# Softmax reciprocals by transfers: whole banks copied, one row of sums spread over 128 partitions, broadcast back from memory

## The chip, the cores and the metric

One Trainium2 chip, all 8 cores; each core runs the same program on its own share of the batch and no core waits for another. The metric is the device time of one execution on the slowest core, in microseconds. Engines: PE (TensorE, matmuls), ACT (ScalarE, functions by table), DVE (VectorE), POOL (GpSimd), SP (SyncE, which only issues DMAs here).

## The reference

One step of a two-layer backbone over 1536 tokens a core (three groups g = 0, 1, 2 of 512). A layer is: modulated RMSNorm, one input projection, four mixers side by side, an output projection with a gated residual, RMSNorm, a squared-ReLU MLP with a gated residual. The mixers are differential attention, grouped-query attention, latent (MLA) attention, and a bidirectional complex SSM with a GLU. What matters here is the attention's end:

```python
s = jnp.einsum('bqhgd,bkhd->bhgqk', qblk, kf)
p = jax.nn.softmax(s, axis=-1)
return jnp.einsum('bhgqk,bkhd->bqhgd', p, vf)
...
o = rmsnorm(o1 - lam * o2, p['diff_subln_g']) * (1.0 - lam_init)
```

The kernel takes exp of the scores without a division, multiplies with V, and divides the result by the sum of the exponentials at the end.

## The kernel before, in words

Each layer has one long attention stage in which the attention and the SSM run interleaved. It is about 310 us of each layer.

**Units.** The attention is cut into 24 units a layer (`UNITS`). A unit is two heads ("even" and "odd") of one token group. A unit of g = 0 or 1 has 12 steps, one for each 128 keys; a unit of g = 2 has 2. After every second long unit there is a short one. There are 208 steps (`STEPS`). A step is: `score` (PE, L1458, two matmuls of 512 columns into one of two pairs of PSUM banks), `exp` (ACT, L1492, 128x1024 into `pT`), `pv` (PE, L1479, two matmuls, even and odd half, into two of the three banks 4, 5, 6). V has 64 columns of values beside 64 columns of ones, so the even bank holds the result in partitions 0 to 63 and the sum of exponentials, repeated 64 times, in 64 to 127; the odd bank the other way round. `obank(u, i)` gives the bank; of the next unit the even half finds the third bank, and the odd half must wait until the first bank was copied out.

**A unit's end.** `ce` (even bank) and `co` (odd bank) on DVE (L1600, L1601) copy halves of banks, 64 partitions each: values to `Ob`, sums to `Db`, lined up. Then ACT takes Ln (`ral`) and Exp with scale -1 (`rae`) of `Db` (128x512, line L1501, which is that of all of ACT's small functions), and POOL multiplies `Ob` and `Db` (`un`, L1698). `Ob` and `Db` have two buffers, by u % 2, so the copies of unit u + 2 wait for `un` of u. The differential heads then go through `dif`, `dsq` (DVE), `dsum` (PE), `drl`, `dre` (ACT), `dout` (DVE).

**The SSM.** Eight group pairs gp, each in both directions d: `S` (PE, L1545) from parameters that SP loads (`prm`, two tiles, gp % 2), `T` (DVE), `W` (POOL, L1703), `scan` (DVE, L1650), `HT` (DVE), `HP` (POOL), `y` (PE, L1553 and L1558), `ys` (DVE), four steps on POOL, three on ACT, `yg` (POOL, L1751). SP stores each yg to memory in eight issues (`yd`, L1796); after the eighth group it loads them back transposed (`ygT`, L1801), and then the GLU: `z2` and `z1` (PE, L1567), `z2c` (DVE, L1671), `ze`, `zl`, `zx` (ACT), `zout` (DVE). Small matmuls for the next modulation, `ada` (PE L705, POOL L1688 loads, DVE L1681), are strewn between; `wo` (POOL, L1758) loads the eight tiles of the output projection.

**Order.** Each engine runs its instructions in order. The orders are written while the program is built: `attention_work` lists every small piece with its engine, an assumed length, what it comes after, and a rank; `attention_orders` plays these through in assumed time and notes for each of PE, ACT, DVE and POOL in which order to issue them between the steps. A handoff counts as `GAP` = 0.2. In this plan `prm` is ready 8.0 after its buffers come free, `ygT` 12.0 after the last `yg`. SP has no place in the plan: it goes through a fixed loop over gp, then `ygT`, the store of the final state, and three copies of 2 MB that bring the residual back into `Xt` (L1819; g = 0 after the last `yg`, g = 1 after the last `zout`, g = 2 at the end).

Of the kernel before, what the change touches and what calls it, by code (L numbers as in the profile page):

```python
# [361 lines left out]
def _emit(book):  # L362
# [1397 lines left out]
    def sp_attention(l):  # L1760
# [26 lines left out]
        for gp in range(8):  # L1787
            if gp + 2 < 8:
                for w in sSP.new((pe_ax, (l, "y", gp, 1)), (v_ax, (l, "HT", gp, 1))):
                    sp.wait_ge(*w)  # L1790
                params(gp + 2)
            for w in sSP.new((g_ax, (l, "yg", gp))):
                sp.wait_ge(*w)
            i, g0 = gp // 4, (2 * gp) % 8
            for s in range(8):
                sp.dma_start(out=y_dr[l % 2, i, g0 * 16:g0 * 16 + 32, s, :].rearrange("(g c) k -> c g k", c=16),  # L1796
                             in_=Ug[16 * s:16 * s + 16, 2 * gp:2 * gp + 2, :]).then_inc(*d_yd.mark((l, gp, s)))
# [717 lines left out]
```

## Time and profile before

| | us |
|---|---|
| median of 3 runs | 1948.6 |
| lowest, highest | 1945.19, 1965.34 |
| the profiled execution | 1942.32 |
| its span, slowest core | 1941.3 |
| spans of the 8 cores | 1925.9 to 1941.3 |
| ACT's exps, both layers | 414.6 |
| PE's scores, values | 245.9, 254.4 |
| DVE's copies L1600, L1601 | 33.1 + 33.1, 66.1 |

The profile shows the slowest core. The last three lines are busy time of groups of instructions. Matmuls overlap and a few of their records are missing, so their count and busy time are a little low.

### The profile page before, as it was taken

What the parts mean: (1) busy time and instruction counts of PE and PEld (TensorE: products, weight loads), DVE (VectorE), ACT (ScalarE), POOL (GpSimd) and SP (SyncE); (2) the same over time, 40 slices, a digit from 0 to 9 for tenths busy, and PEclk for the clock granted to TensorE, in tenths of its full rate; (3) what the DMA queues carried; (4) which work ended last, traced back from release to release, by engine and by line L of the source; (5) the groups of instructions that cost most, each with busy time, mean ns of one, the idle gap of its engine ahead of it and who ended that gap; (6) DMA issues with size and microseconds to landing.
All of it is one profiled execution on the core that took longest, in us unless ns stands there. A gap on an engine that the chain in (4) does not pass through costs nothing.

```text
span 1941.3 us, 25318 instructions; the slowest of 8 cores (1925.9 to 1941.3 us)
## 1 busy us (share of the span) xinstructions
PE 1572.9 (81%) x7619; PEld 714.6 (37%) x7766; DVE 997.4 (51%) x1809; ACT 935.0 (48%) x1375; POOL 508.5 (26%) x658
## 2 busy tenths in 40 slices
PE   1575766777788899998998776787698999999995
PEld 0343322333233344444443322333322334444442
DVE  4744474885244666565335255688324464242334
ACT  3441666888586341111024467788769341202123
POOL 2253803676121002232210310477501100000000
PEclk9976798999899999999999888899999999999997
DMA  9744524344651542313232840444531412224203
GB/s 165 187 136 116 83 38 90 81 99 73 134 109 46 106 96 58 65 42 88 67 85 103 177 89 3 100 94 92 94 73 44 97 35 44 44 44 87 44 1 130
DMA packets 91107, 163.13 MB, mean 84 GB/s; under 512 B 36336, under 2 KB 55408, under 8 KB 84704
## 3 DMA queue, kind: packets, MB, share of 16 engines
q0 software_dynamic: 37616, 76.11, 24.9%
q1 hardware_dynamic: 53360, 85.40, 13.6%
q8 instruction: 67, 1.10, 0.2%
q14 instruction: 64, 0.52, 0.1%
HBM read 195.55 MB, written 42.01 MB: 122 GB/s over the span
## 4 chain that ended last, share of the span: by engine, by line
PE 57%; DVE 15%; issue 9%; ACT 8%; DMA 6%; POOL 2%; SPq 2%; DVEq 0%; ACTq 0%; another core or an unknown queue 0%; POOLq 0%
PE pp L1890 17%; PE pp L1866 16%; PE pp L1458 5%; PE pp L1479 5%; PE pp L1844 4%; DVE Qr L792 2%; PE pp L1206 2%; DVE Xr L1650 2%; PE pp L1567 2%; ACT Nr L608 2%; DVE Xr L1601 2%; DMA Ur<-wada 1%; PE pp L614 1%; ACT Qr L1292 1%; DVE Xr L1589 1%
## 5 line engine op out<-in xcount | busy, mean ns | idle before, releaser
L1492 ACT ACTIVATE Xr<-pp 128x1024 bf16<-128x1024 f32 x416 | 414.6, 1024 | 108.1 <-PE pp L1458 106.1
L1866 PE MATMUL pp<-Hr,Vr 128*128 128x512 bf16 x1504 | 337.3, 381 | 2.0 <-issue 0.3
L1890 PE MATMUL pp<-Kr,Vr 128*128 128x512 bf16 x1503 | 335.3, 381 | 2.1 <-issue 0.3
L1876 ACT ACTIVATE Vr<-pp 128x512 bf16<-128x512 f32 x192 | 114.3, 597 | 442.6 <-PE pp L1866 422.9
L1458 PE MATMUL pp<-Qr,Kr 128*128 128x512 bf16 (+1 forms) x860 | 245.9, 371 | 48.4 <-ACT Xr L1492 29.8
L1479 PE MATMUL pp<-Xr,Vr 128*128 128x512 bf16 (+1 forms) x879 | 254.4, 369 | 37.0 <-DVE Xr L1601 36.2
L1899 DVE SCALAR_TENSOR_TENSOR Xr<-pp,mod_sb,Xr 128x512 f32<-128x512 f32 x192 | 143.1, 750 | 160.9 <-PE pp L1890 155.6
L1890 PEld LDWEIGHTS pp<-Kr,Vr 128*128 128x128 bf16 x1536 | 150.7, 98 | 182.0 <-issue 4.0
L1866 PEld LDWEIGHTS pp<-Hr,Vr 128*128 128x128 bf16 x1536 | 150.6, 98 | 181.4 <-issue 4.0
L1882 DVE TENSOR_TENSOR Kr<-Vr 128x512 bf16<-128x512 bf16 x192 | 89.5, 474 | 193.9 <-ACT Vr L1876 193.9
L1206 PE MATMUL pp<-Hr,Xr 128*128 128x512 bf16 x470 | 129.3, 424 | 23.0 <-DVE Xr L1332 10.7
L608 ACT ACTIVATE Nr<-Xr 128x512 bf16<-128x512 f32 x120 | 70.1, 623 | 160.1 <-PE pp L614 150.7
L1479 PEld LDWEIGHTS pp<-Xr,Vr 128*128 128x128 bf16 x896 | 86.9, 98 | 145.4 <-issue 63.3
L1458 PEld LDWEIGHTS pp<-Qr,Kr 128*128 128x128 bf16 x896 | 72.5, 98 | 163.0 <-issue 145.7
L647 DVE SCALAR_TENSOR_TENSOR Nr<-Xr,mod_sb,Nr 128x512 f32<-128x512 f32 x96 | 74.9, 799 | 62.2 <-ACT Nr L627 53.3
L792 DVE TENSOR_TENSOR Qr<-Qr 128x512 f32<-128x512 f32 (+4 forms) x155 | 98.5, 659 | 5.0 <-DVE Qr L792 0.5
L614 PE MATMUL pp<-Nr,mats_sb 128*128 128x512 bf16 x118 | 48.4, 430 | 61.1 <-ACT Nr L608 56.8
L1844 PE MATMUL pp<-Hr,Kr 128*128 128x512 bf16 x376 | 84.9, 384 | 0.6 <-DVE Xr L1853 0.2
L1918 POOL DMA_DIRECT2D Vr<-w x16 | 8.7, 548 | 291.1 <-PE pp L1866 290.5
L1206 PEld LDWEIGHTS pp<-Hr,Xr 128*128 128x128 bf16 x480 | 50.5, 107 | 91.7 <-issue 49.1
L1688 POOL DMA_DIRECT2D Ur<-wada x80 | 46.2, 579 | 105.7 <-PE pp L705 77.5
L1703 POOL TENSOR_TENSOR Xr<-Xr 128x384 f32<-128x384 f32 x32 | 33.2, 1039 | 149.5 <-DVE Xr L1638 147.1
(203 smaller groups left out, 2005.1 us busy)
## 6 DMA issues: line engine op xcount, KB each, us to landing
Vr<-w POOLq DMA_DIRECT2D x32, 1024.0 KB, 11.5
Ur<-wada POOLq DMA_DIRECT2D x80, 256.0 KB, 4.2
Xr<-xT SPq DMA_DIRECT2D x6, 2048.0 KB, 13.3
Xr<-prm_dr SPq DMA_DIRECT2D x16, 512.0 KB, 3.7
...
```

The source lines that it names most:

```text
L608: act.activation(out=sqn[n % 2], in_=Xt[:, g, c, :], func=AF.Square).then_inc(*a_sq.mark(n))
L792: return chain(dve.tensor_tensor(out=out, in0=a, in1=b, op=op), key)
L1206: ins = pe.matmul(bank(b), lhsT=ring[n % RING][:, c, :], rhs=Ht[:, c, g * 512:(g + 1) * 512], start=(c == 0), stop=(c == 7))
L1458: ins = pe.matmul(PP[i % 2][:, at:at + n], lhsT=Kt[:, kt, kc], rhs=Qt[:, g, hs, qc], start=(at % 512 == 0), stop=True, skip_group_check=True)
L1479: ins = pe.matmul(bank(obank(u, e))[:, qc], lhsT=V4[:, vt, h["v"], 64 * e:64 * e + 128], rhs=pT[i % 3][:, at:at + n], start=(k == 0 and j ...
L1492: act.activation(out=pT[i % 3], in_=PP[i % 2][:, :], func=AF.Exp, scale=UNITS[u][1]["sc"]).then_inc(*a_ex.mark((l, i)))
L1844: ins = pe.matmul(bank(b), lhsT=wo[f][:, c, :], rhs=Ht[:, c, g * 512:(g + 1) * 512], start=(c == 0), stop=(c == 7))
L1866: ins = pe.matmul(bank(b), lhsT=W1V[n % 4][:, c, m0:m0 + 128], rhs=Ht[:, c, g * 512:(g + 1) * 512], start=(c == 0), stop=(c == 7))
L1876: act.activation(out=rl[n % 4], in_=bank(PBANK["w1", l, q, g, j]), func=AF.Relu).then_inc(*a_rl.mark((l, q, g, j)))
L1882: dve.tensor_tensor(out=aT[:, j, g * 512:(g + 1) * 512], in0=rl[n % 4], in1=rl[n % 4], op=MUL).then_inc(*v_w1.mark((l, q, g, j)))
L1890: ins = pe.matmul(bank(b), lhsT=W2V[2 + j // 4][:, j % 4, f * 128:(f + 1) * 128], rhs=aT[:, j, g * 512:(g + 1) * 512], start=(j == 0), sto ...
L1899: dve.scalar_tensor_tensor(out=Xt[:, g, f, :], in0=bank(PBANK["w2", l, q, g, f]), scalar=mod[:, l, 40 + f, cd:cd + 1], in1=Xt[:, g, f, :], ...
```

## The change

For 22 of a layer's 24 units (all but the last two, `ON_ACT`) the pieces after `pv` are these: `ce` and `co` each copy one whole bank, 128x512, the even one to `Ob`, the odd one to `Db`. SP reads the sums of the even half from one partition of `Ob` (row 64) and those of the odd half from one of `Db` (row 0), 512 numbers each, into a tile of 128 partitions x 4 (`rd`, two issues). DVE takes the reciprocals of the 128x8 tile (`rr`). SP stores them to memory (`ws`), waits for the store, and reads each row back broadcast over 64 partitions (`bl`, two issues): those of the even half over `Db`'s partitions 0 to 63, those of the odd half over `Ob`'s 64 to 127. `un` then multiplies as before. `ral` and `rae` stay for the last two units only.

SP gets an order of its own from the plan, with `prm`, `yd`, `ygT`, the state store `fin`, and the new pieces. What is in flight is counted by `LANDS`. The copies into `Xt` of g = 0 and 1 are issued by POOL (`xre`), that of g = 2 by SP at the end as before. As the plan is played through anew, the places of all pieces on all engines can shift.

```diff
+ON_ACT = (len(UNITS) - 2, len(UNITS) - 1)
...
-        put(("ce", u), "dve", 1.4, pre, 0)
-        put(("co", u), "dve", 1.4, [("ce", u)], 0)
-        put(("ral", u), "act", 0.66, [("co", u)], 1)
-        put(("rae", u), "act", 0.64, [("ral", u)], 1)
-        end = [("rae", u)]
+        put(("ce", u), "dve", 1.4 if u in ON_ACT else 0.7, pre, 0)
+        put(("co", u), "dve", 1.4 if u in ON_ACT else 0.7, [("ce", u)], 0)
+        if u in ON_ACT:
+            put(("ral", u), "act", 0.66, [("co", u)], 1)
+            put(("rae", u), "act", 0.64, [("ral", u)], 1)
+            end = [("rae", u)]
+        else:
+            put(("rd", u), "sp", 0.3, [("co", u)], 0)
+            put(("rr", u), "dve", 0.2, [("landed", "rd", u)], 0)
+            put(("ws", u), "sp", 0.15, [("rr", u)], 0)
+            put(("bl", u), "sp", 0.3, [("landed", "ws", u)], 0)
+            end = [("landed", "bl", u)]
...
-            put(("S", gp, d), "pe", 0.55, [("prm", gp)] + old[d:d + 1], 1)
+            put(("S", gp, d), "pe", 0.55, [("landed", "prm", gp)] + old[d:d + 1], 1)
...
-        put(("z2", f, g), "pe", 0.45, [("ygT",)] + old, 1)
+        put(("z2", f, g), "pe", 0.45, [("landed", "ygT", 0)] + old, 1)
...
+    put(("xre", 0), "pool", 0.8, [("yg", 7)], 3)
+    put(("xre", 1), "pool", 0.8, [("zout", f, g) for f in range(2) for g in range(3)], 3)
+    for gp in range(8):
+        if gp + 2 < 8:
+            put(("prm", gp + 2), "sp", 0.3, [("y", gp, 1), ("HT", gp, 1)], 1)
+        put(("yd", gp), "sp", 0.8, [("yg", gp)], 1)
+    put(("ygT", 0), "sp", 0.3, [("landed", "yd", 7)], 1)
+    put(("fin", 0), "sp", 0.15, [("HP", 7, 1)], 2)
...
+LANDS = dict(rd=2.2, ws=2.2, bl=3.0, prm=5.0, yd=2.5, ygT=5.0)
...
-        if x[0] == "prm":
-            return max(end_of(("y", x[1] - 2, 1)), end_of(("HT", x[1] - 2, 1)), end_of(("yg", x[1] - 3)) if x[1] > 2 else 0.0) + 8.0
-        if x[0] == "ygT":
-            return end_of(("yg", 7)) + 12.0
+        if x[0] == "landed":
+            return end_of(x[1:]) + LANDS[x[1]]
...
+    rden_dr = nc.dram_tensor("rden_dr", [2, 2, 128, 4], F32).ap()
...
+    rc = [f32v(Xr, 48640 + 32 * i, 8).rearrange("p (e j) -> p e j", e=2) for i in range(2)]
...
-            dve.tensor_copy(Db[u % 2][here, :], b[there, :])
-            dve.tensor_copy(Ob[u % 2][here, :], b[here, :]).then_inc(*v_un.mark((l, u, i)))
+            if u in ON_ACT:
+                dve.tensor_copy(Db[u % 2][here, :], b[there, :])
+                dve.tensor_copy(Ob[u % 2][here, :], b[here, :]).then_inc(*v_un.mark((l, u, i)))
+            else:
+
+                dve.tensor_copy((Db if i else Ob)[u % 2], b).then_inc(*v_un.mark((l, u, i)))
+        elif op[0] == "rr":
+            u = op[1]
+            for w in sDVE.new((d_rd[u % 2], (l, u, 1))):
+                dve.wait_ge(*w)
+            dve.reciprocal(rc[u % 2], rc[u % 2]).then_inc(*v_un.mark((l, "rr", u)))
...
+            for w in sPOOL.new((v_ax, (l, "zout", 1, 2)) if g else (g_ax, (l, "yg", 7))):
+                pool.wait_ge(*w)
+            pool.dma_start(out=Xt[:, g, :, :], in_=(xT_d if l == 0 else xpark)[:, g, :, :]).then_inc(*d_xr[g].mark(l))
...
+                for w in sSP.new((v_un, (l, u, 1))):
+                    sp.wait_ge(*w)
+                for i, t in enumerate((Ob[u % 2][64:65, :], Db[u % 2][0:1, :])):
+                    sp.dma_start(out=rc[u % 2][:, i, :], in_=t.rearrange("o (p j) -> o p j", j=4)).then_inc(*d_rd[u % 2].mark((l, u, i)))
+            elif op[0] == "ws":
+                u = op[1]
+                for w in sSP.new((v_un, (l, "rr", u))):
+                    sp.wait_ge(*w)
+                sp.dma_start(out=rden_dr[u % 2].rearrange("e p j -> p e j"), in_=rc[u % 2]).then_inc(*d_ws[u % 2].mark((l, u)))
+            elif op[0] == "bl":
+
+                u = op[1]
+                for w in sSP.new((d_ws[u % 2], (l, u))):
+                    sp.wait_ge(*w)
+                for i, t in enumerate((Db[u % 2][0:64, :], Ob[u % 2][64:128, :])):
+                    sp.dma_start(out=t, in_=rden_dr[u % 2, i:i + 1].rearrange("e p j -> e (p j)").to_broadcast([64, 512])).then_inc(
+                        *d_bl[u % 2].mark((l, u, i)))
...
+        for op in ORDERS[l]["sp"]:
+            aside(op)
```

## Rows read from the trace of the kernel before

**Rows 1.** The page: busy time and share of each engine over the span.

```profile
PE 1572.9 (81%) x7619; PEld 714.6 (37%) x7766; DVE 997.4 (51%) x1809; ACT 935.0 (48%) x1375; POOL 508.5 (26%) x658
```

**Rows 2.** Stretches (from:to, length, busy per engine, clock, DMA) of both attention stages.

```profile
299.00:613.00 314.00, 243.80 (x1427) 108.14 (x1454) 171.79 (x352) 249.95 (x306) 141.51 (x212) 0.95 0.46 91
1213.00:1522.00 309.00, 240.94 (x1298) 103.05 (x1323) 167.64 (x335) 249.43 (x306) 131.93 (x196) 0.96 0.37 78
299.00:480.00 181.00, 138.58 (x893) 67.73 (x909) 125.15 (x271) 148.63 (x183) 115.44 (x176) 0.96 0.45 89
...
342.00:450.00 108.00, 85.61 (x563) 42.86 (x572) 89.93 (x193) 92.60 (x115) 78.50 (x121) 1.00 0.43 89
```

**Rows 3.** Chain that ended last, by line, 299 to 480 us.

```profile
by line: issue 15.0%; PE pp L1458 13.7%; PE pp L1479 12.7%; DVE Xr L1650 11.3%; DVE Xr L1589 6.7%; DVE Xr L1601 5.6%; SPq L1784 3.6%; ACT Xr L1492 2.7%; DVE Xr L1600 2.5%; PE pp L1545 2.2%; DMA Xr<-u_dr 2.0%; DMA y_dr<-Xr 1.6%; SPq L1796 1.
```

**Rows 4.** The same chain by line, 480 to 613 us.

```profile
by line: PE pp L1458 17.5%; PE pp L1479 17.4%; DMA Ur<-wada 14.1%; PE pp L1567 12.3%; DMA Xr<-y_dr 8.8%; issue 8.7%; ACT Xr L1492 5.3%; DVE Xr L1601 3.6%; DMA y_dr<-Xr 2.2%; PE pp L705 2.1%; ACT Xr L1501 1.8%; DVE Xr L1671 1.6%; DVE Xr L160
```

**Rows 5.** The same chain by line, 1218 to 1400 us.

```profile
by line: issue 16.1%; PE pp L1479 13.0%; PE pp L1458 12.7%; DVE Xr L1650 10.6%; DVE Xr L1589 6.7%; DMA Xr<-y_dr 6.7%; DVE Xr L1601 5.6%; DVE Xr L1600 2.4%; ACT Xr L1492 2.1%; PE pp L1545 2.1%; POOL Xr L1703 1.7%; SPq L1796 1.6%; DMA y_dr<-X
```

**Rows 6.** Groups of instructions by line, engine and shape, both layers.

```profile
L1492 ACT ACTIVATE Xr<-pp 128x1024 bf16<-128x1024 f32 x416 | 414.6, 1024 | 108.1 <-PE pp L1458 106.1 <-PE pp L1479 0.8
...
L1479 PE MATMUL pp<-Xr,Vr 128*128 128x512 bf16 (+1 forms) x879 | 254.4, 369 | 37.0 <-DVE Xr L1601 36.2
L1458 PE MATMUL pp<-Qr,Kr 128*128 128x512 bf16 (+1 forms) x860 | 245.9, 371 | 48.4 <-ACT Xr L1492 29.8 <-ACT Qr L1292 13.1 <-DVE Xr L1601 0.8
...
L1601 DVE COPY Xr<-pp 64x512 f32<-64x512 f32 x96 | 66.1, 689 | 1.3
...
L1501 ACT ACTIVATE Xr<-Xr 128x512 f32<-128x512 f32 x72 | 45.2, 628 | 12.9 <-DVE Xr L1671 7.7 <-DVE Xr L1601 5.0
...
L1600 DVE COPY Xr<-pp 64x512 f32<-64x512 f32 x48 | 33.1, 689 | 42.0 <-PE pp L1479 40.9
...
L1501 ACT ACTIVATE Ur<-Ur 128x512 f32<-128x512 f32 x48 | 30.2, 629 | 5.8 <-DVE Xr L1601 5.7
...
L1681 DVE TENSOR_SCALAR mod_sb<-pp,cols_sb 128x2 f32<-128x2 f32 x80 | 16.8, 210 | 68.8 <-PE pp L705 68.3
...
L1671 DVE TENSOR_SCALAR Xr<-pp 128x512 f32<-128x512 f32 x12 | 8.3, 692 | 37.5 <-PE pp L1567 37.5
```

**Rows 7.** PE in order of time at one unit's end.

```profile
343.37 0.59 PE L1458 MATMUL pp<-Qr,Kr 128*128 128x512 bf16 x2
343.80 0.38 PE L1479 MATMUL pp<-Xr,Vr 128*128 128x512 bf16 x1
345.19 0.38 PE L1479 MATMUL pp<-Xr,Vr 128*128 128x512 bf16 x1 [1.01 <-DVE Xr L1601]
```

**Rows 8.** POOL in order of time: the last yg, then weight loads.

```profile
474.19 1.01 POOL L1751 TENSOR_TENSOR Xr<-Xr,yt_sb 128x384 bf16<-128x384 f32 x1
...
480.59 1.60 POOL L1758 DMA_DIRECT2D Kr<-wout  x3
```

**Rows 9.** SP's DMA issues in order of time.

```profile
475.27 3.57 SPq L1796 DMA_DIRECT2D y_dr<-Xr  x8
481.40 1.49 SPq L1801 DMA_DIRECT2D Xr<-y_dr  x2
482.93 0.59 SPq L1805 DMA_DIRECT2D nst<-Nr  x1
```

**Rows 10.** PE's wait for ygT in layer 0.

```profile
493.67 1.88 PE L1567 MATMUL pp<-Xr,wglu_sb 128*128 128x512 bf16 x2 [7.70 <-DMA Xr<-y_dr]
```

**Rows 11.** DMA issues by tile: KB each, median us to landing.

```profile
Xr<-prm_dr SPq DMA_DIRECT2D x16, 512.0 KB, 3.7
...
y_dr<-Xr SPq DMA_DIRECT2D x128, 12.0 KB, 2.3
...
nst<-Nr SPq DMA_DIRECT2D x2, 96.0 KB, 12.8
```

**Rows 12.** A stretch of layer 0 inside that wait.

```profile
485.00:495.00 10.00, 2.30 (x9) 0.68 (x8) 1.83 (x3) 2.97 (x4) 1.63 (x2) 0.67 1.07 221
```

More of the change, by code:

```diff
@@ L270, in attention_orders @@
     work = attention_work(ada)
-    ended = {("prm", 0): 0.0, ("prm", 1): 0.0, ("tile", 0): 2.0, ("tile", 1): 3.0}
-    left = {e: [x for x in work if work[x][0] == e] for e in ("pe", "act", "dve", "pool")}
+    ended = {("prm", 0): -LANDS["prm"], ("prm", 1): -LANDS["prm"], ("tile", 0): 2.0, ("tile", 1): 3.0}
+    left = {e: [x for x in work if work[x][0] == e] for e in ("pe", "act", "dve", "pool", "sp")}
     order = {e: [] for e in left}
@@ L315, in attention_orders @@
         moved = False
-        for e in ("pe", "act", "dve", "pool"):
+        for e in ("pe", "act", "dve", "pool", "sp"):
             if free[e] > now:
@@ L341, in attention_orders @@
         if not moved:
-            now = min(t for t in [*free.values(), *[v + GAP for v in ended.values()], *[start_of(x) for x in left["pe"]]] if t > now)
+            now = min(t for t in [*free.values(), *[v + GAP for v in ended.values()], *[v + LANDS[k[0]] + GAP for k, v in ended.items() if k[0] in LANDS], *[start_of(x) for x in left["pe"]]] if t > now)
             assert now < never, "the orders cannot be met"
@@ L574, in _emit @@
     d_x = [C(f"d_x{i}", 16) for i in range(3)]
+    d_xr = [C(f"d_xr{i}", 16) for i in range(3)]
     d_cst, d_ccast, d_small, d_park, d_y = [C("d_" + n, 16) for n in ("cst", "ccast", "small", "park", "y")]
@@ L583, in _emit @@
     d_ud, d_ug, d_yd, d_yt, d_dm, d_fin = [C("d_" + n, 16) for n in ("ud", "ug", "yd", "yt", "dm", "fin")]
+    d_rd, d_ws, d_bl = [[C(f"d_{n}{i}", 16) for i in range(2)] for n in ("rd", "ws", "bl")]
     d_prm = [C(f"d_prm{i}", 16) for i in range(2)]
@@ L1694, in pool_aux @@
             same = pair_of(u)[1] if dst[0] == "d" and dst[2] == 0 else None
-            for w in sPOOL.new((a_ax, (l, "rae", u)),
+            for w in sPOOL.new((a_ax, (l, "rae", u)) if u in ON_ACT else (d_bl[u % 2], (l, u, 1)),
                                *([(v_un, (l, "dout", same))] if same is not None else [])):
@@ L1786, in sp_attention, with aside @@
         params(1)
-        for gp in range(8):
-            if gp + 2 < 8:
-                for w in sSP.new((pe_ax, (l, "y", gp, 1)), (v_ax, (l, "HT", gp, 1))):
+        def aside(op):
+            if op[0] == "prm":
+                for w in sSP.new((pe_ax, (l, "y", op[1] - 2, 1)), (v_ax, (l, "HT", op[1] - 2, 1))):
                     sp.wait_ge(*w)
[L1791 to L1797, printed above, removed]
@@ L1824, in _emit @@
+        for op in ORDERS[l]["sp"]:
+            aside(op)
+        for w in sSP.new((pe_pv_c, (l, len(STEPS) - 1)), (g_un, (l, len(UNITS) - 2)), (g_un, (l, len(UNITS) - 1)),
+                         *[(v_un, (l, "dout", u)) for u in DIFF_ENDS]):
+            sp.wait_ge(*w)
+        sp.dma_start(out=Xt[:, 2, :, :], in_=(xT_d if l == 0 else xpark)[:, 2, :, :]).then_inc(*d_xr[2].mark(l))
     DIFF_ENDS = [u for u, x in enumerate(UNITS) if x[2][0] == "d" and x[2][2] == 1]
@@ L1850, in dve_oproj @@
         for f in range(8):
-            for w in sDVE.new((pe_op, (l, g, f)), (d_x[g], ("re", l))):
+            for w in sDVE.new((pe_op, (l, g, f)), (d_xr[g], l)):
                 dve.wait_ge(*w)
```

43 lines of the change are left out of this document (23 added, 20 removed).

## The prediction

> **What bounds the kernel now.** Read the page's first part before anything else: no engine is near full over the span, PE is the busiest at 81% [rows 1]. So the question is what the two attention stages (299 to 613 us and 1213 to 1522 us), the only ones the change touches, are made of. In each, ACT is busy 250 us and PE 241 to 244 us of about 310 us, DVE 170, POOL 132 to 142 [rows 2]: nothing is saturated, two engines are close to it and hand work to each other step by step. Inside the first stage, 342 to 450 us, where the scans of the SSM run beside attention, ACT has 92.6, DVE 89.9, PE 85.6 and POOL 78.5 of 108 us [rows 2]: all four are tightly packed, and a delay of one has little room.
>
> The chain of waits says which of these set the end. In the first 181 us of layer 0 it runs through PE's scores and values (13.7 + 12.7%), DVE's scans (11.3%), and DVE's two copies of a finished unit, L1601 and L1600 (5.6 + 2.5%); the exps of ACT have 2.7% [rows 3]. In the rest of layer 0 it is PE again, the ada weights, the GLU matmuls, the load of ygT (8.8%), L1601 with 3.6% and ACT's small functions L1501 with 1.8% [rows 4]. Layer 1 repeats this: 5.6 + 2.4% in the same first part [rows 5]. ACT, though busiest, is rarely late.
>
> The groups by line give sizes. PE's L1479 sat idle 36.2 us behind L1601, and PE's L1458 29.8 us behind exps; ACT's exps sat idle 106.1 us behind PE [rows 6]. One unit's end in order of time shows the first: the even half of the new unit starts at 343.80, its odd half at 345.19, after 1.01 us of waiting for a copy [rows 7]. The odd half writes the bank that the old unit's even half held, so it waits for ce, two copies of 689 ns.
>
> **The change, part by part.** The sum is made against the profiled execution, 1942.3 us.
>
> DVE copies. Four 64x512 copies of 689 ns become two of 128x512 for 44 of the 48 units (22 in each layer). For the new shape out of PSUM the nearest row is L1671, 128x512 f32 at 692 ns [rows 6], so I take 0.69 us each: 88 fewer, 60.7 us less on DVE, and ce takes 0.69 instead of 1.38 us. What lies on the path: the chain has 8.1% of 181 us = 14.7 us of copies in the first part of layer 0 [rows 3], 8.0% of 182 us = 14.6 us in layer 1 [rows 5], and in the rest 3.6% of 133 us = 4.8 us for L1601 [rows 4], with L1600 at about half of that again (the ratio of rows 3) 7 us, twice for two layers. That is 43 us; half of it goes, for 44 of 48 units: **20 us**. Upper bound: PE waited 36.2 us, at most 0.69 us of each of some 35 waits goes, 24 us. Lower bound 8 us, if ACT is late wherever PE comes free earlier. Next late at a unit's end is the exp of the step.
>
> The reciprocals on VectorE are new. The nearest row is the 128x2 operation L1681 at 210 ns [rows 6]; 44 of them are 9 us of DVE work, under a sixth of what the copies give back. Their work I cost at nothing on the path, covered by that; their waits are costed below.
>
> ACT. Ln and Exp of 128x512, 628 and 629 ns [rows 6], go 88 times: 55 us less. PE's waits for exps are 29.8 us, and these are 88 of ACT's some 204 small functions, so 12.8 us would be the upper bound if every such wait came from them; the chain has 1.8% of 133 us = 2.4 us of L1501 in a layer's second part [rows 4], 5 us for two. I take **8 us**, nearer to the chain. ACT falls from 250 to about 222 us a stage (44 x 0.63), so afterwards PE is the fuller engine.
>
> The place of the GLU matmuls. The hand-written plan fixes where z2 stands among PE's steps. It put ygT 12.0 us after the last yg; now it is 0.8 + 2.5 + 0.3 + 5.0 with three gaps of 0.2, that is 9.2 us, about 3 us earlier. In the trace the last yg ended at 475.20 (474.19 + 1.01) [rows 8], the eight y_dr stores were issued until 478.84, ygT's loads at 481.40 [rows 9], and z2 began at 493.67 after 7.70 us of idle PE [rows 10], 18.5 us after yg. The data don't come earlier, so PE gets there 3 us sooner and waits 3 us longer: **+6 us** for two layers, bounds 0 and +9. In that stretch the granted clock was 0.67 and the DMA engines were full (1.07) [rows 12]: the weight loads of Wout, eight in all from 480.59 on [rows 8], are in flight. The copy of 2 MB into Xt moves from SP, behind ygT, to POOL, where it may start right after the last yg, ahead of ygT. I count nothing for this beyond the bound of +9, since the queues are full in both versions.
>
> The transfers. Each unit now goes co, two row reads (rd), reciprocal (rr), store (ws), two broadcasts (bl), un. The plan allows 0.3 + 2.2, 0.2, 0.15 + 2.2, 0.3 + 3.0 and five gaps of 0.2: 9.35 us. From rows: SP needs 3.57 us for eight issues, 0.45 us each [rows 9]; a 12 KB transfer lands in 2.3 us and one of 512 KB in 3.7 [rows 11], and the 256 KB of bl I put at the latter. 0.9 + 2.3 + 0.2 + 0.45 + 2.3 + 0.9 + 3.7 and five handoffs of 0.1 make 11.25 us, 1.9 us later than planned. That a unit's buffers are wanted only at the end of the unit after next, at least 14 us away (12 steps of an exp of 1.02 us and the two of a short unit), hides the chain itself. What isn't hidden is order: DVE waits in line at rr (behind it are T, scan, HT and the next ce), POOL at un (behind it W, HP and the y steps, and through these S and y on PE), SP at rr and at ws's landing (behind it prm, yd and other units' rd). A yd takes 3.57 us where the plan has 0.8 [rows 9], and holds up an rd behind it. 26 units end in the two SSM stretches; at 1.9 us each that is 49 us of lateness. POOL is idle 27% of those stretches and DVE 17% [rows 2], so a part is absorbed. I take a sixth, **+8 us**; bounds 0 and half, +25.
>
> A rule of the Trainium skill speaks against this part: the page "DMA: Bandwidth & Descriptors", in its section "Anatomy of one DMA — SWDGE (gpsimd) path", gives a transfer a fixed cost of about 2.0 us, mostly the receipt of the last write, and says the delay can be surprisingly long when the target is HBM. Its section "Rules for kernel authors" says that below 64 KB one pays mostly overhead. By that, as an estimate, three transfers in series are at least 6 us of latency, against 8.3 us in my sum, so the total would stay; the trace agrees with the size (2.3 us for 12 KB).
>
> Moves with one answer: the state store and Xt's g = 2 copy keep their waits and cost nothing new; POOL gets four more DMA issues, as wout's take 0.54 us each (1.60 for three) [rows 8], 2 us of an engine with room there.
>
> Sum: -20 - 8 + 6 + 8 = **-14 us**, 1942.3 to 1928.3. The median of the runs shown, 1948.6, stands 6.3 us above the profiled execution; with that the forecast is **1934.6 us**.
>
> **The rivals.**
>
> Both engines gain in full. ACT and DVE are relieved at once, the ends of the bounds hold (-24 - 13) and the transfers and the z step cost nothing: -37, **1911.6**. For it: the 106.1 us that ACT waits for PE [rows 6] are there to shrink. Against it: the ygT wait, which nothing shortens.
>
> Nothing reaches the end. PE's waits for copies turn into waits for exps, since ACT needs 1.02 us a step and PE's four matmuls of the step less than that: the copies at their lower bound, ACT at nothing, the z step as it is, -8 + 6 = -2, **1946.6**. For it: ACT is the busiest engine of the stage. Against it: the exps have only 2.7% of the chain [rows 3].
>
> The wait that takes the place (slower). In the SSM stretches un on POOL and rr on DVE come 1.9 us late for every unit and nothing absorbs it, so S and y stall on PE: 26 x 1.9 = 49 in place of 8, -22 + 49 = +27, **1975.6**. The other three terms make -22 over 44 units, so it decides from 0.5 us of stall a unit. For it: 342 to 450 us [rows 2]. Against it: POOL has 30 us free there.
>
> The burst. At the end of yg the 2 MB copy and Wout's loads fill the queues, and a small transfer then takes as long as the state store did, 12.8 us for 96 KB [rows 11]. Three in series with 2.5 us of issues and reciprocal are 41 us; the unit that ends at 484 us then isn't free when its buffers are wanted, some 31 us later (14 us of steps, the idle 7.7, GLU matmuls between), and rr holds DVE for up to 12 us: about 12 us a layer, -14 + 24 = +10, **1958.6**. It decides from 9.5 us a transfer. The same page of the Trainium skill says in "Queues, rings and completion order" that each DMA engine takes turns between its queues, a packet at a time, by which a short transfer isn't held until the long ones end; the state store's row points the other way here.
>
> **How the numbers follow.** Forecast 0.40, full gain 0.20, nothing reaches the end 0.15, burst 0.13, the wait in its place 0.12. The likeliest is 1934.6, its own range 1925 to 1945. The range of all goes from 1908, just under the full gain, to 1966: it takes in the burst and leaves out most of the slower rival and of what may beat the full gain, under 2 in 10. About 1% (1929.1 and 1968.1) is what a measurement of this kernel can tell from no change. Faster by more: the full gain 0.20 and a third of the forecast, 0.33. Slower by more: two thirds of the slower rival and the upper end of the burst, 0.11. Within 1%: 0.56.
>
> **What would show it.** In the profile after: 128x512 copies at 0.69 us, and PE's L1479 idle behind them at some 12 us instead of 36.2 (first term). PE's idle behind exps down to about 22 (second). z2's wait at 10 to 11 us a layer (third). A DVE wait at the reciprocal under 0.5 us each, and little idle of POOL's multiplication in the SSM stretches while something stands behind it (fourth). I am wrong if the landing of rd, ws or bl is well over 4 us outside the burst, if the orders the plan writes bring the SSM's steps into a worse place for PE, or if PE's idle sum does not fall at all.

## The result and the profile after

| | us |
|---|---|
| before, median of 4 runs beside it | 1949.97 |
| after, the profiled execution | 2068.42 |
| its span, slowest core | 2067.4 |
| after, median of 4 runs | 2195.68 |
| ratio after/before, with 95% interval | 1.061 [1.0505, 1.0714] |

In three further runs of the changed kernel the cores of one die had a lower clock; they raise its median and are left out of the ratio. The two others are 2068.4 and 2074.8 us, mean 2071.6: some 122 us slower than before, where 1934.6 was forecast and the range ended at 1966.

The page of the changed kernel, in the order in which it was read before: busy time, DMA packets, the chain by engine and by line.

```profile
PE 1632.7 (79%) x7766; PEld 732.8 (35%) x7766; DVE 934.7 (45%) x1765; ACT 897.5 (43%) x1287; POOL 508.6 (25%) x662
...
DMA packets 122789, 175.06 MB, mean 85 GB/s; under 512 B 62384, under 2 KB 81456, under 8 KB 116384
...
PE 50%; DMA 17%; DVE 9%; issue 7%; ACT 6%; SPq 6%; POOL 4%; DVEq 0%; ACTq 0%; POOLq 0%
PE pp L1946 16%; PE pp L1922 15%; DMA rden_dr<-Xr 4%; PE pp L1900 4%; PE pp L1480 3%; DMA Xr<-rden_dr 3%; PE pp L1501 2%; SPq L1856 2%; DMA Xr<-Xr 2%; PE pp L1589 2%; DMA Xr<-tab_dr 2%; PE pp L1228 2%; DVE Qr L814 2%; ACT Nr L630 1%; PE pp L636 1%
```

DVE has 63 us less and ACT 38 us less than in [rows 1]: the relief is there. But PE's share fell from 81 to 79%, and in the chain by line transfers between SBUF and `rden_dr`, SP's `yd` (L1856) and the load of `tab_dr` (the second half of `prm`) stand where copies stood. The packets under 512 B went from 36,336 to 62,384.

Both attention stages of the changed kernel, columns as in [rows 2].

```profile
302.00:690.00 388.00, 272.48 (x1463) 117.96 (x1462) 143.70 (x336) 232.85 (x265) 142.65 (x215) 0.83 0.50 89
1292.00:1655.00 363.00, 265.68 (x1349) 113.48 (x1349) 142.87 (x321) 233.00 (x267) 133.96 (x200) 0.87 0.41 83
```

From the first exp to the last (start to start) it is 378.8 and 355.1 us, where it was 310.5 and 305.9: 68 + 49 = 117 us, nearly the whole loss. ACT's work fell to 233 us a stage, not to the 222 of the prediction, and all four engines are now idle for a quarter or more of it. The granted clock of PE is 0.83 and 0.87 of full speed, where it was 0.95 and 0.96, and PE was busy 70 and 73% of the stretches, where it was 78%.

Groups by line of the changed kernel, as [rows 6]: exp, scores, values, S, z2 with z1, DVE's copies and reciprocals, POOL's `un`.

```profile
L1514 ACT ACTIVATE Xr<-pp 128x1024 bf16<-128x1024 f32 x416 | 412.3, 1023 | 221.2 <-PE pp L1480 218.6 <-PE pp L1501 1.2
...
L1480 PE MATMUL pp<-Qr,Kr 128*128 128x512 bf16 (+1 forms) x896 | 277.0, 400 | 30.0 <-ACT Xr L1514 15.5 <-ACT Qr L1314 13.1
L1501 PE MATMUL pp<-Xr,Vr 128*128 128x512 bf16 (+1 forms) x896 | 275.6, 394 | 20.5 <-DVE Xr L1627 18.8 <-DVE Xr L1624 1.4
...
L1589 PE MATMUL pp<-Xr,wglu_sb 128*128 128x512 bf16 x48 | 45.1, 1029 | 40.2 <-DMA Xr<-y_dr 39.0 <-DVE Hr L1611 0.2
...
L1567 PE MATMUL pp<-Xr 128*128 128x192 bf16 x128 | 22.4, 318 | 62.2 <-DMA Xr<-tab_dr 28.0 <-DMA Xr<-u_dr 20.7 <-DVE mod_sb L1712 11.2
...
L1627 DVE COPY Xr<-pp 128x512 f32<-128x512 f32 x66 | 44.5, 683 | 30.8 <-PE pp L1501 27.3 <-POOL Xr L1729 3.5
...
L1632 DVE RECIPROCAL Xr<-Xr 128x8 f32<-128x8 f32 x44 | 8.7, 198 | 89.9 <-DMA Xr<-Xr 55.4 <-DMA Xr<-Ur 34.5
...
L1729 POOL TENSOR_TENSOR Xr<-Xr,Ur 128x512 f32<-128x512 f32 x12 | 15.1, 1262 | 58.4 <-DMA Xr<-rden_dr 58.3
...
L1729 POOL TENSOR_TENSOR Xr<-Xr 128x512 f32<-128x512 f32 x8 | 10.1, 1263 | 53.6 <-DMA Xr<-rden_dr 53.5
```

PE behind the copies: 18.8 us after 36.2. PE behind exps: 15.5 after 29.8. These are the waits that the first two terms of the forecast were to shorten. Against them, exps now wait 218.6 us for scores (106.1 before), and PE waits for `tab_dr`, `y_dr`, `mod_sb`. DVE stands 89.9 us at 44 reciprocals, POOL 177 us at `un` for `rden_dr` (all forms together).

One unit's end, SP in order of time, then DVE's and POOL's side of the same unit. Compare `rd` at 330.79, `rr`, `ws`, `bl`, `un`.

```profile
330.79 1.20 SPq L1836 DMA_DIRECT2D Xr<-Xr  x2
337.96 0.38 SPq L1841 DMA_DIRECT2D rden_dr<-Xr  x1
341.72 1.11 SPq L1848 DMA_DIRECT2D Xr<-rden_dr  x2
...
337.68 0.20 DVE L1632 RECIPROCAL Xr<-Xr 128x8 f32<-128x8 f32 x1 [3.49 <-DMA Xr<-Xr]
...
349.17 1.26 POOL L1729 TENSOR_TENSOR Hr<-Xr 128x512 bf16<-128x512 f32 x1 [5.75 <-DMA Xr<-rden_dr]
```

The chain that the plan gives 9.35 us and the prediction 11.25 takes 18.4 here (330.79 to 349.17): 6.9 to the reciprocal, 4.0 to the issue of `bl`, 7.5 to `un`. With `rd` and `un` paired in order over all 44 units of both layers it takes 10.4 to 27.5 us, 17.2 in the mean.

DMA issues of the changed kernel by tile, columns as [rows 11].

```profile
Ur<-wada POOLq DMA_DIRECT2D x80, 256.0 KB, 5.1
Xr<-rden_dr SPq DMA_DIRECT2D x66, 128.0 KB, 3.9
...
Xr<-prm_dr SPq DMA_DIRECT2D x16, 512.0 KB, 5.0
Xr<-tab_dr SPq DMA_DIRECT2D x16, 384.0 KB, 6.1
...
y_dr<-Xr SPq DMA_DIRECT2D x128, 12.0 KB, 2.1
...
Xr<-Xr SPq DMA_DIRECT2D x66, 2.0 KB, 3.4
...
rden_dr<-Xr SPq DMA_DIRECT2D x44, 4.0 KB, 3.5
```

Median landings are 3.4 and 3.5 us for 2 and 4 KB (2.3 was taken), 3.9 for `bl` (3.7 was taken), and 5.0 for the parameters, which took 3.7 before.

### The profile page after: what moved, and what is told of

Its sections match the earlier page's. It is cut to its first block, busy times and chain, and to the rows that moved or that the text cites. A ratio compares the mean times of both kernels' runs of the same rounds, so it can differ in the third digit from the quotient of the medians.

```text
span 2067.4 us, 25640 instructions; the slowest of 8 cores (2043.4 to 2067.4 us)
## 1 busy us (share of the span) xinstructions
PE 1632.7 (79%) x7766; PEld 732.8 (35%) x7766; DVE 934.7 (45%) x1765; ACT 897.5 (43%) x1287; POOL 508.6 (25%) x662
## 4 chain that ended last, share of the span: by engine, by line
PE 50%; DMA 17%; DVE 9%; issue 7%; ACT 6%; SPq 6%; POOL 4%; DVEq 0%; ACTq 0%; POOLq 0%
PE pp L1946 16%; PE pp L1922 15%; DMA rden_dr<-Xr 4%; PE pp L1900 4%; PE pp L1480 3%; DMA Xr<-rden_dr 3%; PE pp L1501 2%; SPq L1856 2%; DMA Xr<-Xr 2%; PE pp L1589 2%; DMA Xr<-tab_dr 2%; PE pp L1228 2%; DVE Qr L814 2%; ACT Nr L630 1%; PE pp L636 1%
## 5 line engine op out<-in xcount | busy, mean ns | idle before, releaser
L1514 ACT ACTIVATE Xr<-pp 128x1024 bf16<-128x1024 f32 x416 | 412.3, 1023 | 221.2 <-PE pp L1480 218.6
L1480 PE MATMUL pp<-Qr,Kr 128*128 128x512 bf16 (+1 forms) x896 | 277.0, 400 | 30.0 <-ACT Xr L1514 15.5
L1501 PE MATMUL pp<-Xr,Vr 128*128 128x512 bf16 (+1 forms) x896 | 275.6, 394 | 20.5 <-DVE Xr L1627 18.8
L1228 PE MATMUL pp<-Hr,Xr 128*128 128x512 bf16 x480 | 133.5, 431 | 24.5 <-DVE Xr L1354 11.2
L1501 PEld LDWEIGHTS pp<-Xr,Vr 128*128 128x128 bf16 x896 | 92.3, 104 | 136.8 <-issue 62.4
L1480 PEld LDWEIGHTS pp<-Qr,Kr 128*128 128x128 bf16 x896 | 79.3, 104 | 157.0 <-issue 141.6
```

What stands on the lines that cost most here:

```text
L1228: ins = pe.matmul(bank(b), lhsT=ring[n % RING][:, c, :], rhs=Ht[:, c, g * 512:(g + 1) * 512], start=(c == 0), stop=(c == 7))
L1480: ins = pe.matmul(PP[i % 2][:, at:at + n], lhsT=Kt[:, kt, kc], rhs=Qt[:, g, hs, qc], start=(at % 512 == 0), stop=True, skip_group_check=True)
L1501: ins = pe.matmul(bank(obank(u, e))[:, qc], lhsT=V4[:, vt, h["v"], 64 * e:64 * e + 128], rhs=pT[i % 3][:, at:at + n], start=(k == 0 and j ...
L1514: act.activation(out=pT[i % 3], in_=PP[i % 2][:, :], func=AF.Exp, scale=UNITS[u][1]["sc"]).then_inc(*a_ex.mark((l, i)))
```

## The experiments

Fourteen kernels ran. "Order" below is the new plan with SP in it and the two copies on POOL. The times are medians of the runs that entered the ratios; the kernel before stood at 1947.5 (x1 to x4), 1948.1 (x5 to x8), 1950.0 (x9 to x11) and 1950.7 (x12 to x14).

**x1: the order alone.** All 24 units keep four half copies, Ln and Exp; no transfers.

```diff
-ON_ACT = (len(UNITS) - 2, len(UNITS) - 1)
+ON_ACT = tuple(range(len(UNITS)))
```

> The changed kernel with all 24 units of a layer in ON_ACT: four 64-partition copies, Ln and Exp on ACT and no row transfers, but with the plan of SP, the new landing times for prm and ygT, and the copies into Xt of g = 0 and 1 on POOL. Theory A (the loss comes from engines standing in line for the row transfers, which take longer than the plan allows): about the time of before, 1945 to 1965, with z2 waiting 10 to 20 us a layer for ygT. Theory B (the new plan, SP's order and the moved 2 MB copies cost most of it): over 2000. Theory C (the small packets crowd the DMA queues): as A.

Measured: 1986.8, ratio 1.020 [1.0159, 1.0241], +39 us. The copies and small functions keep the lines L1624 and L1523 in this kernel. PE's wait at z2 is 35.8 us (15.9 before) and PE's wait behind copies 44.6 (36.2). So 39 of the 122 us come without any transfer for the reciprocals. The time lies between what the two theories expected.

**x2: the relief alone.** Whole banks copied, `un` straight after `co`, no reciprocal and no transfer; nothing is divided by the sums in 22 of 24 units.

```diff
-            put(("rd", u), "sp", 0.3, [("co", u)], 0)
...
-            put(("bl", u), "sp", 0.3, [("landed", "ws", u)], 0)
-            end = [("landed", "bl", u)]
+            end = [("co", u)]
...
-            for w in sPOOL.new(... else (d_bl[u % 2], (l, u, 1)),
+            for w in sPOOL.new(... else (v_un, (l, u, 1)),
```

> The changed kernel with rd, rr, ws and bl left out for 22 units a layer: whole banks are copied and POOL multiplies values by raw sums, so nothing is divided; no Ln, no Exp, no transfer. It is the most that the relief of ACT and DVE could bring. By the prediction's terms (-20 - 8 + 6) about 1920 to 1930. If the relief is worth nothing on the path: 1945 to 1960. Theory B (the plan itself): over 2000.

Measured: 1931.5, ratio 0.9915 [0.9893, 0.9938]. From x1 to x2 the copies and ACT's functions give back 55 us; the relief is real. It is larger than the 28 us of the forecast, but it starts from x1's slower order. This kernel too has the 2 MB copy on POOL, and z2 waits only 14.6 us for ygT in it, as before the change.

**x3: the plan with measured times.** The change whole, its plan with what the trace showed.

```diff
-LANDS = dict(rd=2.2, ws=2.2, bl=3.0, prm=5.0, yd=2.5, ygT=5.0)
+LANDS = dict(rd=4.5, ws=4.5, bl=5.0, prm=6.5, yd=3.0, ygT=12.0)
```

SP's pieces went to 1.15 (`rd`, `bl`), 0.4 (`ws`), 0.8 (`prm`, `ygT`) and 3.8 (`yd`).

> The changed kernel, only the plan's assumed times replaced by those of its own trace: rd, ws, bl land after 4.5, 4.5, 5.0 in place of 2.2, 2.2, 3.0, prm 6.5, ygT 12, yd 3.0; SP's issues 1.15, 0.4, 1.15, prm 0.8, yd 3.8. The instructions are the same, their order differs. Theory A in the form that the plan's places come too early: most of the 115 us comes back, 1950 to 1990, DVE's idle at the reciprocal under 20 us (90 in the changed kernel) and POOL's at the multiplication under 80. Theory A in the form that the queues are slow and uneven whatever the plan: 2020 to 2060. Theory C: 2040 to 2068.

Measured: 2000.5, ratio 1.0271 [1.0232, 1.0309]: 71 us come back (2071.6 to 2000.5) from the order of the same instructions. z2's wait falls to 5.6 us. It is less than expected: DVE still waits 58.9 us at the reciprocal and POOL 111.5 at `un`, where under 20 and under 80 were expected.

**x4: transfers only where no SSM runs beside them.**

```diff
-ON_ACT = (len(UNITS) - 2, len(UNITS) - 1)
+ON_ACT = tuple(range(14)) + (len(UNITS) - 2, len(UNITS) - 1)
```

> The changed kernel with transfers only for units 14 to 21 of each layer, which end after the SSM's scans; units 0 to 13 and the last two on ACT. Theory A with the SSM stretch as its place: 1940 to 1965, since DVE and POOL have room there and nothing of the SSM stands behind them. If each transfer costs the same everywhere (theory C, or a price for a unit): a third of the loss, 1985 to 1995.

Measured: 1981.8, ratio 1.0175 [1.0096, 1.0253], not apart from x1; 1940 to 1965 was expected if the loss lay beside the scans. 16 of 44 units have transfers here. Their share of the 85 us from x1 to the changed kernel would be 31, and 5 us less than x1, give or take some 17, were measured. So the transfers cost less after the SSM than beside the scans. That they cost nothing there is not shown, since these units have the relief as well.

**x5 and x6: the first 2 MB copy held until ygT has landed,** in the changed kernel (x5) and in x1 (x6).

```diff
-            for w in sPOOL.new((v_ax, (l, "zout", 1, 2)) if g else (g_ax, (l, "yg", 7))):
+            for w in sPOOL.new((v_ax, (l, "zout", 1, 2)) if g else (d_yt, (l, 1))):
```

> The changed kernel with one thing undone in effect: POOL's 2 MB copy into Xt of g = 0 waits until ygT has landed, instead of starting right after the last yg. If that copy is what slows the stores of yg and ygT's load (z2 waited 39 us in the changed kernel, 16 in the one before): 2035 to 2050, z2's wait 15 to 25 us. If the early place of z2 alone makes that wait: no change, 2060 to 2070.

> The kernel of x1 (all units on ACT, new plan, 1986.8) with the 2 MB copy of g = 0 held back until ygT has landed. If the copy explains the loss of x1: 1950 to 1965. If the plan's new places do: 1975 to 1990.

Measured: x5 2080.7, ratio 1.0681 [1.0609, 1.0752], no gain, though z2's wait for ygT fell to 20.3 us as expected. x6: one time that can be compared, 1967.0, so no interval; its profiled span is 1965.9 against 1987.1 in x1. The last eight stores and the load of ygT on SP in order of time, in the changed kernel:

```profile
521.01 4.28 SPq L1856 DMA_DIRECT2D y_dr<-Xr  x8
539.47 1.03 SPq L1862 DMA_DIRECT2D Xr<-y_dr  x2
```

The same on SP in x6:

```profile
480.67 3.68 SPq L1856 DMA_DIRECT2D y_dr<-Xr  x8
486.45 0.81 SPq L1862 DMA_DIRECT2D Xr<-y_dr  x2
```

PE's group of the GLU in x1:

```profile
L1589 PE MATMUL pp<-Xr,wglu_sb 128*128 128x512 bf16 x48 | 45.2, 1030 | 36.9 <-DMA Xr<-y_dr 35.8 <-DVE Hr L1611 0.2 <-DVE Xr L1702 0.2
```

And in x6:

```profile
L1589 PE MATMUL pp<-Xr,wglu_sb 128*128 128x512 bf16 x48 | 45.2, 1031 | 18.6 <-DMA Xr<-y_dr 17.4
```

In the changed kernel the eight stores are out at 525.3 and ygT is issued at 539.47, 14 us later, since the copy was issued on POOL at 521.23; before it was 2.5 us [rows 9]. With the copy held it is 4.0 us in x5 (521.82 to 525.78) and 2.1 in x6 (480.67 + 3.68 to 486.45), and in x6 the wait for `y_dr` falls from 35.8 to 17.4. In x1's order this is worth about 20 us by one run; in the changed kernel it is worth nothing that can be seen, as other late work (`mod_sb` 15.3 us) takes its place.

**x7, x8, x9: transfers as a mere load.** x2 with `rd`, `ws` and `bl` of the same sizes and packets beside it, reading constants and with `bl` going to memory, so that their data enters nothing (22 units stay undivided, as in x2). In x9 `rd`, `ws` and `bl` all read constants, so none needs the one before. In x7 only SP waits for landings, in x8 DVE also waits for `rd` and does a 128x8 copy in the reciprocal's place, in x9 SP doesn't wait either.

```diff
-                for i, t in enumerate((Ob[u % 2][64:65, :], Db[u % 2][0:1, :])):
+                for i, t in enumerate((mats_f[64:65, :], mats_f[0:1, :])):
...
-                for i, t in enumerate((Db[u % 2][0:64, :], Ob[u % 2][64:128, :])):
+                for i, t in enumerate((dump_dr[u % 2, 0], dump_dr[u % 2, 1])):
```

> The kernel of x2 (no reciprocal, 1931.5) with all the transfers added back as a load: SP issues rd, ws and bl of the same number and size of packets in the same order and waits for their landing as before, but rd reads a constant and bl writes to memory, and neither DVE nor POOL waits for any of them; values are multiplied by raw sums. Theory A (DVE and POOL standing in line): 1930 to 1955. Theory C (packets crowd the queues) or SP's line (prm and yd late behind the transfers): 2000 or more.

> The kernel of x7 with DVE's piece rr back in its place (a copy of the 128x8 tile instead of the reciprocal, as the data are a constant): DVE waits for rd, SP for DVE, POOL's multiplication for nothing of it. The step from x7 to x8 is the price of DVE's wait, the step from x8 to the changed kernel (2068) that of POOL's wait and of buffers that come free later. Theory A with both waits alike: 1960 to 2000. If POOL's wait is nearly all of it: as x7.

> The kernel of x7 (nobody but SP waits for the transfers, nothing divided, 2006) with SP's waits for their landing gone too: rd and ws read constants, bl reads an input row, so SP issues the five of a unit without a wait for the one before; packets, sizes and places are the same. If SP's line is the cause of x7's 75 us over x2 (parameters issued late behind waits for ws and rd): 1935 to 1955, PE's wait for tab_dr back from 46.9 to under 15 us. If the packets in the queues, or SP's time to issue them, are the cause: 1985 to 2010, tab_dr 35 or more.

Measured: x7 2006.2, ratio 1.0298 [1.0254, 1.0342]; x8 2010.7, 1.0321 [1.0277, 1.0365]; x9 2011.5, 1.0316 [1.0294, 1.0338]. 75 us are lost over x2 by adding transfers that no engine but SP waits for, and without SP's waiting (x9) the loss is the same. What is added is more than packets: SP also spends time to issue them, and its order has more in it. The 4 us from x7 to x8 lie within the intervals of both.

**x10: few long packets in place of the 16-byte ones.** x9, with `rd` and `ws` moving the same bytes as rows of 2 KB to memory.

```diff
-                    sp.dma_start(out=rc[u % 2][:, i, :], in_=t.rearrange("o (p j) -> o p j", j=4))...
+                    sp.dma_start(out=row_dr[u % 2, i:i + 1], in_=t)...
...
-                sp.dma_start(out=rden_dr[u % 2].rearrange("e p j -> p e j"), in_=mats_f[:, 0:8]...)...
+                sp.dma_start(out=row_dr[u % 2, 2:4], in_=mats_f[32:34, :])...
```

> The kernel of x9 with the 512 packets of 16 bytes of a unit (rd and ws) replaced by a few long ones of the same bytes, from one or two partitions to rows in memory; bl as before. If short packets crowd the queues: below x9 by 15 us or more, prm's landing back from 4.9 to about 3.6 us. If the issue time or bl's 256 KB does: as x9.

Measured: 1950.7, ratio 1.0007 [0.9986, 1.0027]. This edit gives back 61 of the 80 us between x2 and x9. PE's groups of the GLU and of S in x9:

```profile
L1590 PE MATMUL pp<-Xr,wglu_sb 128*128 128x512 bf16 x48 | 45.2, 1030 | 35.2 <-DMA Xr<-y_dr 34.0
...
L1568 PE MATMUL pp<-Xr 128*128 128x192 bf16 x128 | 20.6, 298 | 68.8 <-DMA Xr<-tab_dr 48.7 <-DMA Xr<-u_dr 20.0
```

The same two groups in x10:

```profile
L1591 PE MATMUL pp<-Xr,wglu_sb 128*128 128x512 bf16 x48 | 45.2, 1030 | 14.8 <-DMA Xr<-y_dr 13.7
...
L1569 PE MATMUL pp<-Xr 128*128 128x192 bf16 x128 | 19.4, 284 | 37.6 <-DMA Xr<-tab_dr 18.7 <-DMA Xr<-u_dr 18.6
```

The wait for `tab_dr` goes from 48.7 to 18.7 us, that for `y_dr` from 34.0 to 13.7: together 50 of the 61. The bytes are the same (175.05 and 175.04 MB), the packets 24,288 fewer (122,788 and 98,500). Other work's transfers land later beside the short packets. In x9:

```profile
Xr<-tab_dr SPq DMA_DIRECT2D x16, 384.0 KB, 7.0
...
y_dr<-Xr SPq DMA_DIRECT2D x128, 12.0 KB, 2.9
```

In x10:

```profile
Xr<-tab_dr SPq DMA_DIRECT2D x16, 384.0 KB, 5.2
...
y_dr<-Xr SPq DMA_DIRECT2D x128, 12.0 KB, 2.2
```

x10 changes two things besides the packets. The rows land in memory instead of SBUF, and SP issues the copies faster. One unit's `rd` and `ws` in x9:

```profile
368.19 1.14 SPq L1838 DMA_DIRECT2D Xr<-mats_sb  x2
...
373.25 0.42 SPq L1843 DMA_DIRECT2D rden_dr<-mats_sb  x1
```

And in x10:

```profile
363.93 0.52 SPq L1839 DMA_DIRECT2D row_dr<-mats_sb  x2
...
368.18 0.27 SPq L1844 DMA_DIRECT2D row_dr<-mats_sb  x1
```

Over both attention stages SP spends 151 us issuing the added transfers in x9 and 96 in x10. x12, which keeps the rows in SBUF and SP's issue time nearly as it was, is the check on both.

**x11: another way to save the copies.** The kernel before, with Ln reading the sums from PSUM.

```diff
+            link(op, Db[u % 2][here, :], bank(obank(u, i))[there, :], AF.Ln, ...)
...
-            dve.tensor_copy(Db[u % 2][here, :], b[there, :])
```

> The kernel before, with its own plan, with a relief of DVE alone and no transfer: ACT takes Ln of each bank's sums straight from PSUM into Db (two of 64 partitions), then Exp as before, and DVE copies the values only, two copies for four. Computes the reference. ACT has 0.6 us more a unit, DVE 1.4 less. If DVE's copies are what costs (x1 to x2 gave 55 us for Ln, Exp and two copies together): 1930 to 1943. If ACT's load is: 1950 to 1970.

Measured: 1977.9 and 1983.8 in the two runs that can be compared, no interval; slower than before by some 31 us, and slower than either expectation. PE's values wait for ACT's Ln for 16.8 + 13.2 us, since a bank now comes free only when two engines have read it. So DVE's relief alone could not be priced this way.

**x12, x13, x14: the change with packets of 128 bytes.** The row of sums goes to 16 partitions x 32 inside the region of repeated sums, and the reciprocal is 16x64. x13 has also x3's plan, x14 also the held copy.

```diff
-    rc = [f32v(Xr, 48640 + 32 * i, 8).rearrange("p (e j) -> p e j", e=2) for i in range(2)]
+    rc = [t[96:112, 0:64].rearrange("p (e j) -> p e j", e=2) for t in Ob]
...
-                    ... in_=t.rearrange("o (p j) -> o p j", j=4)...
+                    ... in_=t.rearrange("o (p j) -> o p j", j=32)...
```

> The changed kernel whole, with one edit: the row of sums is spread over 16 partitions x 32 instead of 128 x 4 (inside the region of repeated sums, so no tile is added), and the reciprocal is of 16x64 instead of 128x8. The plan and every order stay as they are. A unit then moves 64 short packets of 128 bytes instead of 512 of 16 bytes. Theory C (the 16-byte packets crowd the DMA engines and hold up the parameters, the yg stores and each other): the sum over the unloaded kernels was 57 us, so about 2068 - 57 = 2011 us, 1995 to 2025, landings of rd and ws near 2.5 us instead of 3.4 and 3.5. Theory A (the latency of three transfers in series, waited for by DVE and POOL in their places of the plan): the packets' number hardly matters for one unit's latency, so 2050 to 2070.

> The packets of 128 bytes as in x12, and the plan written with the measured landing and issue times as in x3. Theory C: the two gains are of different things and add up for the most part, 2000 (x3) less 20 to 57, about 1960. Theory A: the plan already gives the transfers their time, so shorter ones bring little, 1990 to 2000.

> x13 and the first 2 MB copy held until ygT has landed, as in x6. This is the version that the experiments point to. Theory C: x13 less 10 to 20 us, the share of the copy in the wait for ygT, about 1945, a little below the kernel before (1950). Theory A (transfers in series cost what they cost, the copy is covered by the measured plan, which puts ygT 12 us after its loads): 1985 to 2000, as x3.

Measured: x12 2013.5, ratio 1.0325 [1.0305, 1.0346]; x13 1994.8, 1.0228 [1.021, 1.0246]; x14 1979.1, 1.0164 [1.0131, 1.0197]. The edit of x12 gives back 58 us (2071.6 to 2013.5) with 19,712 packets fewer, that is 448 in each of 44 units, and with 136 us of SP's issuing against 144 in the changed kernel. So SP's issue time, the rival left by x10, is not needed for the gain. The gain has two parts that x12 doesn't tell apart, though. Other work's transfers land sooner (`tab_dr` 5.6 us after 6.1, PE's wait for it 18.2 after 28.0), and the unit's own chain is shorter (landings below; DVE's wait at the reciprocal 64.7 after 89.9, POOL's at `un` 123 after 177). And packets and plan don't add up: x3 is at 2000.5, so with the measured plan the packets are worth only 6 us, within the intervals; some 1960 was expected if the gains added up. It looks as if both cures remove the same lateness, once by making the transfers shorter and once by not placing work right behind them; that is an inference from the sums. x14, where 1945 was expected, doesn't beat the kernel before. It is 16 us faster than x13, but not through z2, which waited only 3.1 us in x13 already: PE's wait for the ada weights (`Ur` from `wada`, loaded by POOL) goes from 26.1 to 11.6 us. PE's groups of x14:

```profile
L1501 PE MATMUL pp<-Xr,Vr 128*128 128x512 bf16 (+1 forms) x896 | 269.4, 382 | 40.0 <-DVE Xr L1627 37.1 <-DVE Xr L1624 2.9
L1480 PE MATMUL pp<-Qr,Kr 128*128 128x512 bf16 (+1 forms) x896 | 264.5, 385 | 34.1 <-ACT Xr L1514 19.7 <-ACT Qr L1314 13.1
...
L1589 PE MATMUL pp<-Xr,wglu_sb 128*128 128x512 bf16 x48 | 45.1, 1029 | 1.3
```

One wait on PE in x14, and what DVE did ahead of it, in order of time:

```profile
414.79 0.38 PE L1501 MATMUL pp<-Xr,Vr 128*128 128x512 bf16 x1 [1.43 <-DVE Xr L1627]
...
412.85 0.72 DVE L1638 SCALAR_TENSOR_TENSOR Xr<-Xr,lam_sb 128x512 f32<-128x512 f32 x1
413.49 0.55 DVE L1697 COPY Xr<-pp 128x384 f32<-128x384 f32 x1
413.96 0.68 DVE L1627 COPY Xr<-pp 128x512 f32<-128x512 f32 x1
```

z2 waits no more (1.3 us). In its place PE stands 37.1 us behind the copies, as it did before the change. At 414.79 it has waited 1.43 us for a `ce` that comes right behind `dif` (L1638) and `ys` (L1697) on DVE: in the plan with the longer landings the copies stand at other places, and PE waits for them as long as it did for the longer ones. Beside this, scores and values take 385 and 382 ns in x14 where they took 371 and 369 [rows 6], 896 x 27 ns = 24 us; the rest of the distance to the kernel before is not explained.

## Why the prediction was wrong

**DVE's copies, -20: right in direction.** The shape costs 683 and 675 ns against the 690 taken, PE's wait behind them 18.8 us where "some 12 instead of 36.2" was forecast, and 9.0 in x2. In x3 and x14 the wait is back (32.1 and 37.1 us), so it depends on the order as much as on the copy. No run gives the term alone.

**ACT, -8: right in direction.** PE's wait behind exps fell from 29.8 to 15.5, more than the forecast 22. From x1 to x2 both terms give 55 us where 28 were summed, but starting from x1's worse order; against the kernel before x2 is at -16 (1931.5 and 1947.5). That is near the -22 which the first three terms make, but by luck: it is +39 for the order and -55 for the relief, not +6 and -28.

**Place of z2, +6, bounds 0 and +9, and "I count nothing" for the 2 MB copy: wrong.** PE's wait went from 15.9 to 39.0 us, +23. The step that failed is that the queues are full in both versions. Wout's loads began at 480.59, after the yg stores had been issued (478.84) [rows 8, rows 9]; with the copy issued at 521.23, right behind `yg`, the stores themselves were caught. The burst rival named this place but priced it at a unit's end, not at the stores. x1 against x6 shows about 20 us, by one run. x5 shows that in the changed kernel itself the copy's place cost nothing on the whole, and x2 has the copy in this place with a wait of 14.6 us, so its price goes with the order around it. The other 19 us of x1, of which the term of +6 says nothing either, are places of other pieces; which ones was not tried.

**The transfers, +8, bounds 0 and +25: this step failed.** First, one chain takes 17.2 us in the mean (18.4 in the unit shown), not 11.25: the transfers of 2 and 4 KB land in 3.4 and 3.5 us instead of 2.3 (with 3.9 for `bl` the three make 10.8 us, not 8.3), the reciprocal waits 2.0 us each (89.9 / 44) where under 0.5 was forecast, `un` 4.0 (177 / 44). Second, and not in the sum at all: a transfer was costed only by who waits for it. x7 shows 75 us with nobody but SP waiting. The row used for the price (12 KB, 2.3 us, packets of 384 bytes) says nothing on 512 packets of 16 bytes a unit; by x9 and x10 these cost 61 us that the parameters and the yg stores of other work pay, SP's shorter issue in x10 included; in the changed kernel against x12 it is 58 us, a part of it by the unit's own shorter chain.

The Trainium skill, page "DMA: Bandwidth & Descriptors", section "Rules for kernel authors", says that below 64 KB one pays mostly overhead. The prediction read this as latency of the short transfer; x9 against x10 shows the overhead as time taken from the other transfers: `tab_dr` lands in 7.0 us beside the short packets and in 5.2 without them.

**The slower rival** ("the wait that takes the place", 1975.6) was right in sign and in part: DVE's wait costs some 4 us (x7 to x8, within the intervals). The remaining 61 (2010.7 to 2071.6) are POOL's wait at `un` and what follows from it, by difference and not by an experiment: x8 also has `un` at another place of the plan, and its `bl` writes to memory. And x3 returns 71 us by the plan's times alone, as "I am wrong if the landing is well over 4 us" and "if the orders bring the SSM's steps into a worse place" said. It was priced at 1.9 us a unit, from a lateness of 11.25 against 9.35; the true one is some 8 us a unit (17.2 in the mean against 9.35).

**The clock** was in no term. In the changed kernel the scores and values take 400 and 394 ns a matmul against 371 and 369: 896 x (29 + 25) ns = 48 us of longer work, at a granted clock of 0.83 and 0.87 in the two stages after 0.95 and 0.96. In x2, where no engine waits for a transfer of the reciprocals, they are 374 and 373. This work lies inside the 122 us and isn't to be added to them. That the clock is lower because PE waits more is likely but not shown; the clock by itself was not varied.

In sum over the kernel before: order +39 (of which the copy 20 in x1's order), relief -55, transfers as load +75 (mostly the 16-byte packets, as x9 and x10 have it), DVE's wait +4, POOL's wait and what follows +61, together +124 against 122 measured. The steps aren't independent, as x5 and x13 show; each number holds in the order in which the kernels were built up, and the last is what is left over.

## What to carry to other kernels

Price a transfer three times: its latency, who waits for it, and its packets, which come out of everybody else's transfers; here going from 512 packets of 16 bytes a unit to fewer and longer ones gave back as much (58 and 61 us) as all of the relief had given (55). When a plan orders engines by assumed landing times, a wrong time can cost more than the operation itself: the same instructions gained 71 us by measured times. Before a large copy is moved to another queue, look for the small stores that are issued in the same microseconds and for who waits for them.

## What the runs showed that wasn't expected

The reciprocal's time goes by elements per partition and steeply: 128x8 took 198 ns, 16x64 549 ns, for the same 1024 numbers; a 128x16 one in both kernels took 254. Fewer, longer packets thus cost 44 x 0.35 = 15 us of DVE in x12. The 4 KB store lands in 1.4 us in 128-byte packets and 3.5 in 16-byte ones, while the spread over partitions went only from 3.4 to 3.0. DVE's group of the reciprocal in x12:

```profile
L1632 DVE RECIPROCAL Xr<-Xr 16x64 f32<-16x64 f32 x44 | 24.1, 549 | 64.7 <-DMA Xr<-Xr 42.0 <-DMA Xr<-Ur 22.0
```

The landings of `rd` and `ws` in x12, as [rows 11]:

```profile
Xr<-Xr SPq DMA_DIRECT2D x66, 2.0 KB, 3.0
...
rden_dr<-Xr SPq DMA_DIRECT2D x44, 4.0 KB, 1.4
```
